# MLP units between the output projections, and a convolution layer whose layer-norm sums come first

## The diff under test

In layers 0, 1 and 3, four MLP `up` units of token group 0 follow `opx` of group 2, and four of group 1 follow group 3; the fourth norm sum comes after them, and the first quarter of `up` goes by four hidden tiles at a time. Ln and Exp of a group follow its own squares on ScalarE.

In layer 2, cross-attention starts at step 6; `opx` of group 0 is put into steps 32 to 34 and of group 1 after the loop, with an additional load of these weights (`ws_early`). The layer norm's squares of all four groups go to `hT`, all sums come before `opm`, and the subtractions of groups 1 to 3 are all on GpSimd, with four temporary tiles in place of three per group parity. `opx` of groups 2 and 3 remains after `opm`.

```diff
+            W["ws_early", l] = [wview("wout%d" % l, 8, 12, i * 512, (i + 1) * 512) for i in range(2)]
...
     def up_order(hp):
         if hp == 0:
-            return [(j, g) for g in range(4) for j in range(8)]
+            return [(4 * i + j, g) for i in range(2) for g in range(4) for j in range(4)]
...
     def op_and_mlp_pe(pe, l):
-        for g in range(NG):
+        nm_at = {(2, 6): 0, (3, 4): 1} if KINDS[l] == 2 else {(g, 4): g - 1 for g in range(1, NG)}
+        for g in range(2 if KINDS[l] == 2 else 0, NG):
             for o in range(8):
-                if g > 0 and o == 4:
-                    nm_pe(pe, l, 1, g - 1, next_bank())
+                if (g, o) in nm_at:
+                    nm_pe(pe, l, 1, nm_at[g, o], next_bank())
                 opx_pe(pe, l, g, o)
+            if KINDS[l] != 2 and g >= 2:
+                for j in range(4):
+                    up_pe(pe, l, 0, j, g - 2)
+        if KINDS[l] != 2:
+            nm_pe(pe, l, 1, 3, next_bank())
         for hp in range(4):
             for n, (j, g) in enumerate(up_order(hp)):
-                if hp == 0 and n == 2:
-                    nm_pe(pe, l, 1, 3, next_bank())
+                if hp == 0 and KINDS[l] != 2 and n < 8:
+                    continue
+                if hp == 0 and KINDS[l] == 2 and n in (2, 5):
+                    nm_pe(pe, l, 1, 2 + n // 4, next_bank())
                 up_pe(pe, l, hp, j, g)
...
     def op_and_mlp_act(act, l):
-        for g in range(NG):
+        for g in range(3 if KINDS[l] == 2 else 4):
             nm_sq_act(act, l, 1, g)
-            if g > 0:
-                nm_rs_act(act, l, 1, g - 1)
+            if KINDS[l] != 2 and g >= 2:
+                for j in range(4):
+                    up_act(act, l, 0, j, g - 2)
+            if KINDS[l] != 2 or g < 2:
+                nm_rs_act(act, l, 1, g)
...
-    XA0 = 10
+    XA0 = 6
...
+    OPX_TAIL = {32: (0, 1, 2), 33: (3, 4, 5), 34: (6, 7)}
     def cv_pe(pe, l):
...
+            for k, o in enumerate(OPX_TAIL.get(n, ())):
+                opx_pe(pe, l, 0, o, (0, 1, 6)[k])
...
+        for o in range(8):
+            opx_pe(pe, l, 1, o)
...
     def ln_stage_pe(pe, l):
-        ln_pe(pe, l, 0)
-        ln_pe(pe, l, 1)
         for g in range(NG):
-            for o in range(8):
-                opm_pe(pe, l, 8 * g + o, next_bank())
-            if g + 2 < NG:
-                ln_pe(pe, l, g + 2)
+            ln_sums_pe(pe, l, g)
+        for u in range(32):
+            opm_pe(pe, l, u, next_bank())
+
+    def ln_stage_act(act, l):
+        ln_sq_act(act, l)
+        ln_rs_act(act, 0)
+        ln_silu_act(act, l, 0)
+        for g in range(1, NG):
+            ln_rs_act(act, g)
+        for g in range(1, NG):
+            ln_silu_act(act, l, g)
 
     def ln_stage_dve(dve, l):
-        for g in range(NG):
-            ln_dve(dve, l, g)
-            if g > 0:
-                for o in range(8):
-                    opm_dve(dve, l, 8 * (g - 1) + o)
+        ln_sq_dve(dve, l)
+        ln_var_dve(dve, 0)
+        ln_norm_dve(dve, l, 0)
+        for g in range(1, NG):
+            ln_var_dve(dve, g)
+        for g in range(1, NG):
+            ln_norm_dve(dve, l, g)
+            for o in range(8):
+                opm_dve(dve, l, 8 * (g - 1) + o)
         for o in range(8):
             opm_dve(dve, l, 24 + o)
+
+    def ln_sub_on_dve(g, c):
+        return g == 0 and c % 2 == 0
```

More of the change, by code:

```diff
@@ L441, in x_ready @@
         if w == 1:
-            return at("opx", (l, g, c))
+            return at("opm", (l, 31)) if KINDS[l] == 2 and g < 2 else at("opx", (l, g, c))
         if l > 0:
@@ L741, in build_pass, with opx_pe @@
     opx_bank = {}
-    def opx_pe(pe, l, g, o):
-        wi = W["ws", l][o // 4]
-        b = next_bank()
+    def opx_pe(pe, l, g, o, b=None):
+        early = KINDS[l] == 2 and g < 2
+        wi = W["ws_early" if early else "ws", l][o // 4]
+        b = next_bank() if b is None else b
         pe.wait_ge(*hold(b, "opx", (l, g, o)))
@@ L751, in opx_pe @@
             *up("pe_opx", (l, g, o)))
-        if g == 3 and o % 4 == 3:
+        if g == (1 if early else 3) and o % 4 == 3:
             wl.done(wi, "pe_opx", (l, g, o))
@@ L757, in opx_dve @@
         dve.wait_ge(*at("pe_opx", (l, g, o)))
-        if o == 0 and g == 0:
+        if o == 0 and g == (2 if KINDS[l] == 2 else 0):
             dve.wait_ge(*at("opm", (l, 31)))
@@ L846, in op_and_mlp_act @@
     def op_and_mlp_act(act, l):
-        for g in range(NG):
+        for g in range(3 if KINDS[l] == 2 else 4):
             nm_sq_act(act, l, 1, g)
-            if g > 0:
-                nm_rs_act(act, l, 1, g - 1)
+            if KINDS[l] != 2 and g >= 2:
[3 more added lines that the diff above has]
+                nm_rs_act(act, l, 1, g)
         for hp in range(4):
             for n, (j, g) in enumerate(up_order(hp)):
-                if hp == 0 and n == 1:
+                if hp == 0 and KINDS[l] != 2 and n < 8:
+                    continue
+                if hp == 0 and KINDS[l] == 2 and n == 1:
+                    nm_rs_act(act, l, 1, 2)
+                    nm_sq_act(act, l, 1, 3)
+                if hp == 0 and KINDS[l] == 2 and n == 4:
                     nm_rs_act(act, l, 1, 3)
@@ L869, in op_and_mlp_dve @@
     def op_and_mlp_dve(dve, l):
-        for g in range(NG):
+        lag = 2 if KINDS[l] == 2 else 1
+        for g in range(2 if KINDS[l] == 2 else 0, NG):
             for o in range(8):
                 opx_dve(dve, l, g, o)
-            if g > 0:
-                nm_h_dve(dve, l, 1, g - 1)
-        nm_h_dve(dve, l, 1, 3)
+            if g >= lag:
+                nm_h_dve(dve, l, 1, g - lag)
+        for g in range(NG - lag, NG):
+            nm_h_dve(dve, l, 1, g)
         for hp in range(4):
@@ L889, in op_and_mlp_pool @@
         for g in range(NG):
-            load_until(pool, "pe_opx", (l, g, 0))
+            if KINDS[l] == 2 and g < 2:
+                load_until(pool, "pe_opm", (l, 31))
+            else:
+                load_until(pool, "pe_opx", (l, g, 0))
             nm_sq_pool(pool, l, 1, g)
@@ L1709, in cv_dve @@
                 xa_o_dve(dve, l, j - 1)
+            for o in OPX_TAIL.get(n, ()):
+                opx_dve(dve, l, 0, o)
             if n == 0:
                 nm_h_dve(dve, l, 0, 3)
+        for o in range(8):
+            opx_dve(dve, l, 1, o)
     def cv_pool(pool, l):
@@ L1770, in cv_sp, with ln_sq, ln_mu, ln_rs @@
         channels(7)
[L1774 to L1777, removed]
     LN_ENG = ("D", "P", "D", "A", "D", "P", "D", "A")
     ln_bank = {}
-    def ln_pe(pe, l, g):
-        L = ln_bufs(g)
+    def ln_sq(c, g):
+        return hT[:, c, gs(g)]
+    def ln_mu(g):
+        return sc(4096 * g, [GS], F32)
+    def ln_rs(g):
+        return sc(4096 * g + 2048, [GS], F32)
+    def ln_t(n):
+        return sc(16384 + 2048 * (n % 4), [GS], F32)
+    def ln_sums_pe(pe, l, g):
         b1, b2 = next_bank(), next_bank()
@@ L1787, in ln_pe @@
         for c in range(8):
-            if g == 0:
-                pe.wait_ge(*at("yl%d" % c, 0))
-        acc(pe, ps[:, b1, :], [(onesb, mt(c, g)) for c in range(8)]).then_inc(*up("pe_lns", g))
+            pe.wait_ge(*at("yl%d" % c, 0))
+            ins = pe.e.matmul(ps[:, b1, :], onesb, mt(c, g), start=c == 0, stop=c == 7)
+        ins.then_inc(*up("pe_lns", g))
         pe.wait_ge(*hold(b2, "lnvar", g))
@@ L1793, in ln_pe, with ln_sq_act @@
             pe.wait_ge(*at("lnsq" + LN_ENG[c], (g, c)))
-            ins = pe.e.matmul(ps[:, b2, :], onesb, L["sq"][c], start=c == 0, stop=c == 7)
+            ins = pe.e.matmul(ps[:, b2, :], onesb, ln_sq(c, g), start=c == 0, stop=c == 7)
         ins.then_inc(*up("pe_lnq", g))
-    def ln_act(act, l, g):
-        L = ln_bufs(g)
-        b1, b2 = ln_bank[g]
+    def ln_sq_act(act, l):
+        act.wait_ge(*at("pe_xP", (l, 15)))
         for c in range(8):
@@ L1802, in ln_act, with ln_sq_dve @@
                 act.wait_ge(*at("yl%d" % c, 0))
[L1803 to L1819, removed]
+                for g in range(NG):
+                    act.e.activation(ln_sq(c, g), mt(c, g), AF.Square).then_inc(*up("lnsqA", (g, c)))
+    def ln_sq_dve(dve, l):
+        dve.wait_ge(*at("pe_xP", (l, 15)))
         for c in range(8):
@@ L1822, in ln_dve, with ln_sq_pool @@
                 dve.wait_ge(*at("yl%d" % c, 0))
-                if g >= 2:
-                    dve.wait_ge(*at("cvsilu", (l, g - 2, 7)))
-                dve.e.tensor_tensor(L["sq"][c], mt(c, g), mt(c, g), ALU.mult).then_inc(*up("lnsqD", (g, c)))
+                for g in range(NG):
+                    dve.e.tensor_tensor(ln_sq(c, g), mt(c, g), mt(c, g), ALU.mult).then_inc(*up("lnsqD", (g, c)))
+    def ln_sq_pool(pool, l):
+        pool.wait_ge(*at("pe_xP", (l, 15)))
+        for c in range(8):
+            if LN_ENG[c] == "P":
+                pool.wait_ge(*at("yl%d" % c, 0))
+                for g in range(NG):
```

(72 more changed lines are left out.)

## The computation

```python
for layer in range(4):
    h = rms_norm(x, norm_mix_g[layer])
    proj = h @ w_in                       # mixer columns, and 512 for cross-attention
    mix = mixer(proj[..., :-512])         # 2048 x 1024
    xa = memory_cross_attention(proj[..., -512:], ...)   # 4 heads of 128
    x = x + concatenate([mix, xa]) @ w_out[layer]
    h2 = rms_norm(x, norm_mlp_g[layer])
    x = x + square(relu(h2 @ w_up[layer])) @ w_down[layer]   # hidden width 4096

def conformer_conv_mixer(proj, ...):      # layer 2
    u = a * sigmoid(gate)
    y = causal_depthwise_conv(u, width=31) + conv_b
    return silu(layer_norm(y, ln_g, ln_b))    # over the 1024 channels
```

## Baseline

| | |
|---|---|
| median of 3 runs | 3663.76 us |
| profiled execution, its own time | 3664.24 us |
| its span, slowest core | 3662.6 us |
| cores | 3650.4 to 3662.6 us |
| granted TensorE clock, mean by core | 0.977 to 0.979 |
| PE busy | 3363.4 us (92%) |
| ACT busy | 1801.8 us (49%) |
| DVE busy | 1492.7 us (41%) |
| POOL busy | 780.5 us (21%) |

### Its profile

One profiled execution on the slowest core, in us unless ns is written; L12 is line 12 of the kernel. 1 busy time (PEld: TensorE's weight loads), 2 busy tenths in 40 slices (PEclk: granted clock), 3 DMA queues, 4 the chain that ended last, 5 costly groups with the idle time before them and its releaser, 6 DMA issues.

```text
span 3662.6 us, 54485 instructions; the slowest of 8 cores (3650.4 to 3662.6 us)
## 1 busy us (share of the span) xinstructions
PE 3363.4 (92%) x18920; PEld 1628.6 (44%) x18920; DVE 1492.7 (41%) x2411; ACT 1801.8 (49%) x2783; POOL 780.5 (21%) x947
## 2 busy tenths in 40 slices
PE   3779889999989988999999858999998998899999
PEld 1445434444444433444445423444445554344444
DVE  2546534221456535211155457211246774431222
ACT  3657556224547555244436743443247885554322
POOL 2558501000022101000010032010017883100000
PEclk8989999999999999999999979999999999999999
DMA  6132222442320013343235402343312222133233
GB/s 138 18 41 30 30 31 33 52 56 37 47 30 13 13 18 41 47 58 40 36 45 119 111 12 29 53 58 41 39 24 32 30 30 30 24 41 40 36 41 104
DMA packets 259880, 160.03 MB, mean 44 GB/s; under 512 B 4768, under 2 KB 248736, under 8 KB 259616
## 3 DMA queue, kind: packets, MB, share of 16 engines
q0 software_dynamic: 225888, 116.24, 25.7%
q1 hardware_dynamic: 33728, 40.31, 3.5%
HBM read 255.98 MB, written 16.78 MB: 74 GB/s over the span
## 4 chain that ended last, share of the span: by engine, by line
PE 76%; DVE 8%; ACT 7%; issue 5%; DMA 2%; POOL 1%; DVEq 0%; ACTq 0%; POOLq 0%; SPq 0%
PE ps L429 73%; DVE hT L496 2%; DVE scr L1228 2%; ACT scr L1132 1%; ACT scr L1134 1%; ACT mixT L1122 1%; DVE xT L760 1%; PE ps L1403 1%; POOL scr L1312 1%; ACT scr L1126 1%; DVE mixT L692 1%; ACT scr L670 1%; ACT scr L673 1%; DMA wslot<-wup 1%; PE ps L1404 0%
## 5 line engine op out<-in xcount | busy, mean ns | idle before, releaser
L429 PE MATMUL ps<-hT,wslot 128*128 128x512 bf16 x6944 | 1568.1, 382 | 81.5 <-DVE mixT L692 37.3
L429 PE MATMUL ps<-mixT,wslot 128*128 128x512 bf16 (+1 forms) x4640 | 1071.7, 381 | 40.6 <-DVE xT L760 11.3
L429 PEld LDWEIGHTS ps<-hT,wslot 128*128 128x128 bf16 x6944 | 671.4, 98 | 884.6 <-issue 133.8
L820 DVE TENSOR_TENSOR xT<-ps,xT 128x512 f32<-128x512 f32 x512 | 351.7, 691 | 1191.7 <-PE ps L429 1191.7
L801 ACT ACTIVATE scr<-ps 128x512 f32<-128x512 f32 x512 | 304.8, 595 | 867.4 <-PE ps L429 865.9
L429 PEld LDWEIGHTS ps<-mixT,wslot 128*128 128x128 bf16 x4640 | 454.0, 98 | 597.0 <-issue 68.0
L429 PE MATMUL ps<-scr,wslot 128*128 128x512 bf16 (+1 forms) x1120 | 274.3, 370 | 0.0
L803 ACT ACTIVATE mixT<-scr 128x512 bf16<-128x512 f32 x384 | 241.7, 629 | 36.2 <-ACT scr L801 1.1
L416 POOL DMA_DIRECT2D wslot<-wdn x64 | 56.0, 874 | 734.9 <-PE ps L429 734.9
L416 POOL DMA_DIRECT2D wslot<-wup x64 | 56.2, 879 | 622.5 <-PE ps L429 622.5
L429 PE MATMUL ps<-scr,cstb 128*128 128x512 bf16 x462 | 144.5, 384 | 34.4 <-ACT scr L1503 9.5
(11 more groups left out here) (159 smaller groups left out, 3373.6 us busy)
## 6 DMA issues: line engine op xcount, KB each, us to landing
wslot<-wup POOLq DMA_DIRECT2D x64, 512.0 KB, 6.1
wslot<-wdn POOLq DMA_DIRECT2D x64, 512.0 KB, 6.1
wslot<-win POOLq DMA_DIRECT2D x53, 512.0 KB, 6.5
wslot<-wout POOLq DMA_DIRECT2D x24, 512.0 KB, 6.1
xT<-x SPq DMA_DIRECT2D x8, 1024.0 KB, 24.4
wslot<-wkv POOLq DMA_DIRECT2D x16, 512.0 KB, 6.4
y<-xT SPq DMA_DIRECT2D x6, 1024.0 KB, 4.2
ud<-scr SPq DMA_DIRECT2D x8, 512.0 KB, 6.8
```

Of the source, the lines that this page charges most:

```text
L429: ins = pe.e.matmul(out, a, b, start=i == 0, stop=i == len(pairs) - 1)
L820: dve.e.tensor_tensor(xT[:, o, gs(g)], ps[:, mlp_bank["dn", l, hp, o, g], :], xT[:, o, gs(g)], ALU.add).then_inc(*up("dnadd", (l, hp, o, g)))
```

## On the chip

New time over old: 0.9877, so faster.

The changed kernel took 3616.84 us (median) against 3664.34 before; the ratio is 0.9877 with a 95% interval of 0.9856 to 0.9897, that is 1.2% or 45 us (38 to 53) faster.

A forecast was written before the change was run, and what follows sets the result against it. The convolution layer's end was taken as not bound by TensorE, with VectorE pacing its projection. 3664 - 40 (convolution layer) - 10 (other layers) = 3614 us, 8 times in 10 between 3588 and 3642.

The forecast's parts named there:

- The sum, 40 us from the convolution layer and 10 from the others, 3614 us in all: Whole kernel: 3664 less 40 us for the convolution layer and 10 for the other three layers gives 3614 us.
- The wait of 15.96 us for group 1's squares: Convolution layer's end: one 15.96 us wait within the 184 us from loop end to MLP; squares stand behind group 0's normalisation.
- its next step: Projection after the convolution loop: VectorE sets the pace, 16.3 us per group, some 80 us in all, to 2212.
- VectorE paces the projection at eight multiplications and eight additions, 16.3 us a group, 80 us from the first statistics to the end: Projection: 8 x 0.960 + 8 x 1.080 us per group, after 11.4 for first normalisation and about 9 for other statistics.
- GpSimd's eight subtractions, forecast at 11.2 us: Projection in the convolution layer: GpSimd's 8 x 1.394 = 11.2 us per group stays under VectorE's 16.3.
- The loop ends 10 us later: Convolution loop: earlier cross-attention and eight projection units in the loop move its end from 2102.41 to 2112 us.
- Ten of the 50 us worked out for the convolution layer kept back, for cold clock and waits: Convolution layer's end: 2233 against 2283 us before; of these 50 us gained, 40 are counted.
- The other layers: 5.3 us of waits in each, of which a part is lost again because the last group's normalisation gets tighter: Other three layers: TensorE waits some 5.3 us between output projections; MLP units fill this, 10 us gained in all.
- Slower, if new waits keep TensorE at its lower clock through the projection: Projection: 384 matmuls at 0.43 instead of 0.216 us cost 82 us, about 3696 us; over 2% slower has chance 0.02.

## Afterwards

### Why the prediction was right, and which terms were off

The main cause of the 45 us: at the convolution layer's end VectorE paces the projection, and the change takes squares, statistics and most subtractions of the layer norm out from between the four groups. With the whole layer-norm stage put back as it was before, and everything else of the change kept, VectorE took 29.5 us from one group of the projection to the next; with sums first it took 17.7, and the layer was 22.5 us shorter (407.1 against 429.6 us; in both kernels GpSimd's squares started behind the last product that makes the convolution's tap matrices). No run separates what the earlier squares and sums, the subtractions on GpSimd and the fewer loads of ScalarE's function table (3 in place of 7, 1.28 us each) have in this. The second cause is the filled end of the loop, with cross-attention four steps earlier and sixteen units of its projection: 19 to 20 us for the two together. The MLP units in the other three layers gave 13.6 us (8 to 19) alone. Some 9 us of all this were lost again, where GpSimd's squares hold up VectorE.

- *The sum, 40 us from the convolution layer and 10 from the others, 3614 us in all.* The time was 3617, but the terms were off in opposite directions: averaged over the cores the convolution layer's stretch fell by 32.5 us and those of the other layers by 17 in all. That the total came within 3 us is in part luck.
- *The wait of 15.96 us for group 1's squares, taken as a cost to be removed.* Wrong in its place. The first group of the projection waits for its own normalisation anyway: with the wait present it started 24.7 us after the first sum, without it 22.6. The wait was worth 2 us; the gain came from the distance between groups, which the forecast had in its next step.
- *VectorE paces the projection at eight multiplications and eight additions, 16.3 us a group, 80 us from the first statistics to the end.* Right in its mechanism and a little short: 17.7 us a group, 8 x 1.065 + 8 x 1.084 = 17.2 of it busy, and about 86 us from the first reciprocal deviation (2136.7) to the last addition (2222.4). GpSimd's eight subtractions, forecast at 11.2 us, did stay under a group's time, but they were not free for VectorE: four of a group's multiplications come at the pace of the subtractions, 6.28 us for four against 2.52 for the first four.
- *The loop ends 10 us later.* This is the term that failed. Against layer 1's last addition the loop ended at 233 us (2117.1 - 1883.7) where 220.5 was forecast (2112 - 1891.5). Nine of the thirteen are one product for the tap matrices on VectorE that took 9.0 us instead of 0.82 under GpSimd's eight squares, and the wait of 8.94 us on TensorE behind it. With the squares started after the last such product the loop ended at 224 us, and the kernel took 3605.4 us. The forecast gave the moved squares on GpSimd no cost at all.
- *Ten of the 50 us worked out for the convolution layer kept back, for cold clock and waits.* This was too little: some 18 of the 50 were lost. The loop's end, 13 us later than forecast, and the projection, 6 us longer, account for about that. With GpSimd's squares out of the way the layer's stretch was 407.1 us, 41 less than before and near the 40 forecast. The clock did fall, to a mean of 0.77 and 0.78 around the slow product, but with the new wait: without it the clock stayed at 1.00.
- *The other layers: 5.3 us of waits in each, of which a part is lost again because the last group's normalisation gets tighter.* The mechanism was right and the discount was not: the waits between the projections are gone, and the last group's normalisation cost TensorE 0.29 us in layer 0.
- *Slower, if new waits keep TensorE at its lower clock through the projection.* It did not happen: from 2148 to 2222 us the granted clock was 0.91, and 0.84 from 2148 to 2240 before.

### What to carry to other kernels

Where one engine paces a stage, count what stands on that engine between two units of the stage, waits included, and move what depends on nothing later to the front; a long wait on another engine may be worth almost nothing (16 us long here, and worth 2). Before work is moved onto an idle GpSimd, look at what VectorE does in the same microseconds: here a run of eight GpSimd instructions without waits between them held up one VectorE instruction until the whole run was over. One more wait, which starts them behind that instruction, was worth 9 us, a fifth of what the whole change brought.

### What the runs showed of the hardware that was not expected

GpSimd's squares (two reads of one bf16 tile) and the VectorE product that makes the tap matrices (two inputs in SBUF, f32 in and bf16 out) did not share. One VectorE product lasted 9.0 us, through eight GpSimd instructions of 1.03 to 1.05 us, and ended 0.7 us after the last of them; alone it takes 0.82. GpSimd's eight took 8.02 us, as they did in the kernel in which they start after the last product.

Where each GpSimd instruction had a wait of its own (the subtractions, one every 1.57 us, each started by ScalarE), the two engines took turns: beside them a multiplication of VectorE took 1.56 to 1.65 us, against 0.68 to 0.72 without them, and a subtraction 1.60 to 1.61 us against 1.16. That the waits make this difference is not shown; no run changes them alone.

The Trainium skill, page "SBUF — State Buffer", section "SBUF: two separate sides", says that VectorE and GpSimd share one pair of ports as an exclusive lock, which one instruction holds to its end, and that this holds too between a VectorE instruction with two SBUF inputs and a GpSimd one that reads SBUF. The trace agrees that the loser stops altogether. By that rule alone (an estimate from the page and this trace) the product, recorded as started 0.3 us ahead of the first square, would have waited for no more than about one square, 1.03 us; here it lasted until all eight were over, and the measurement decides.
